# exp(acum) taken once on 32 rows, stored as bf16 and spread by a DMA for each chunk, in a hybrid decoder layer

**Profile.** How to read it: one execution, slowest core, us unless ns; L and a number is a source line. 1 busy time by engine, 2 the same in 40 slices (tenths; PEclk the granted TensorE clock), 3 DMA queues, 4 the chain that set the end, 5 groups by cost and what they waited for, 6 DMA issues and landing times.

```text
span 2478.8 us, 42906 instructions; the slowest of 8 cores (2469.7 to 2478.8 us)
## 1 busy us (share of the span) xinstructions
PE 2328.1 (94%) x17248; PEld 1448.0 (58%) x17248; DVE 1119.1 (45%) x1876; ACT 911.5 (37%) x1452; POOL 269.4 (11%) x502
## 2 busy tenths in 40 slices
PE   5999999999997789999999999999999999999996
PEld 3555656555564455555566566666666666666664
DVE  3511755737455657767741374233213311331258
ACT  4543654636545766556654232100110011001133
POOL 1010211101110121111000000000000000000102
PEclk9999999999999899999999999999999999999998
DMA  8223435334442367898656664444444444444533
GB/s 230 88 37 62 85 59 94 65 71 81 70 84 47 56 133 153 176 205 194 164 113 136 129 147 72 69 71 75 69 73 73 68 74 71 70 76 69 91 54 145
DMA packets 163187, 241.60 MB, mean 97 GB/s; under 512 B 34064, under 2 KB 110608, under 8 KB 162992
## 3 DMA queue, kind: packets, MB, share of 16 engines
q0 software_dynamic: 38448, 131.71, 33.4%
q1 hardware_dynamic: 123392, 105.67, 15.5%
q10 hardware_dynamic: 1152, 1.48, 0.2%
HBM read 333.47 MB, written 37.05 MB: 149 GB/s over the span
## 4 chain that ended last, share of the span: by engine, by line
PE 82%; DVE 7%; ACT 7%; issue 3%; DMA 1%; DVEq 0%; ACTq 0%; SPq 0%
PE ps L637 29%; PE ps L1888 19%; PE ps L1906 18%; PE ps L1875 5%; PE ps L614 2%; PE ps L662 2%; PE ps L691 1%; DVE arena L1463 1%; DMA arena<-xp 1%; PE ps L723 1%; ACT arena L1147 1%; PE ps L851 1%; DVE arena L1457 1%; PE ps L1916 1%; ACT L1089 1%
## 5 line engine op out<-in xcount | busy, mean ns | idle before, releaser
L637 PE MATMUL ps<-arena 128*128 128x364 bf16 (+4 forms) x6048 | 987.4, 319 | 10.3 <-DVE arena L1213 5.4
L637 PEld LDWEIGHTS ps<-arena 128*128 128x128 bf16 (+1 forms) x6048 | 579.2, 98 | 357.9 <-issue 40.0
L1888 PE MATMUL ps<-arena 128*128 128x364 bf16 (+1 forms) x3072 | 475.6, 317 | 0.0
L1906 PE MATMUL ps<-arena 128*128 128x364 bf16 x2816 | 435.8, 317 | 0.0
L1888 PEld LDWEIGHTS ps<-arena 128*128 128x128 bf16 x3072 | 300.2, 98 | 174.9 <-issue 0.6
L1906 PEld LDWEIGHTS ps<-arena 128*128 128x128 bf16 x2816 | 274.7, 98 | 160.5
L1954 ACT ACTIVATE arena<-ps 128x728 f32<-128x728 f32 (+1 forms) x128 | 72.9, 622 | 753.2 <-PE ps L1888 753.2
L2014 DVE TENSOR_TENSOR arena<-arena 128x1088 bf16<-128x1088 f32 x64 | 82.6, 1291 | 379.6 <-ACT arena L1954 379.6
L2030 DVE TENSOR_TENSOR arena<-ps,arena 128x728 f32<-128x728 f32 x112 | 79.7, 747 | 249.1 <-PE ps L1906 249.1
L1570 POOL DMA_DIRECT2D arena<-w_in x72 | 39.7, 552 | 839.2 <-PE ps L637 613.2
L1875 PE MATMUL ps<-arena 128*128 128x364 bf16 (+1 forms) x768 | 120.4, 320 | 3.5 <-ACT arena L1112 3.5
(11 more groups left out here) (227 smaller groups left out, 2199.3 us busy)
## 6 DMA issues: line engine op xcount, KB each, us to landing
arena<-w_in POOLq DMA_DIRECT2D x72, 512.0 KB, 6.9
arena<-w_up POOLq DMA_DIRECT2D x64, 512.0 KB, 5.5
arena<-w_down POOLq DMA_DIRECT2D x64, 512.0 KB, 5.5
arena<-ac_dram SPq DMA_DIRECT2D x32, 512.0 KB, 7.9
s_ssd<-arena SPq DMA_DIRECT2D x16, 1024.0 KB, 8.4
arena<-w_out POOLq DMA_DIRECT2D x32, 512.0 KB, 6.4
arena<-xm SPq DMA_DIRECT2D x12, 728.0 KB, 11.1
arena<-xr SPq DMA_DIRECT2D x16, 544.0 KB, 3.7
```

Of the source, the lines that this page charges most:

```text
L637: i = e.matmul(out, lhsT=wt[:, kc, :], rhs=xn[:, kc, c0:c0 + n], start=kc == 0, stop=kc == 15)
L1888: m = e.matmul(bks[:, ti, 0:nt], lhsT=sl[:, kc, :], rhs=hpT[:, kc, t0:t0 + nt], start=kc == 0, stop=kc == 15)
L1906: m = e.matmul(bks[:, ti, 0:nt], lhsT=sl[:, jc, :], rhs=hbuf[:, jc, t0:t0 + nt], start=jc == 0, stop=jc == 15)
```

**Starting point.**

| what | value |
|---|---|
| times of 3 runs, us | 2483.69, 2562.41, 2484.03 |
| profiled execution: own time; span of the slowest core, us | 2480.48; 2478.8 |
| granted TensorE clock, all cores | 0.985 to 0.986 |
| busy: PE, DVE, ACT, POOL, us | 2328.1, 1119.1, 911.5, 269.4 |
| chain that ended last: PE, DVE, ACT | 82%, 7%, 7% |
| window 360 to 640 us: PE busy, ACT busy, DMA share | 266.64, 147.64, 0.42 |
| window 640 to 920 us: PE busy, ACT busy, DMA share | 234.39, 167.31, 0.41 |
| ACT L1074 (exp of seg) waiting for DVE L1313, 215 to 850 us | 29.7 us in 13 waits |
| queue q1 (the SyncE queue): packets, MB, share of 16 engines | 123392, 105.67, 15.5% |

**Reference program.**

```python
acum = jnp.cumsum(dtc * A, axis=2)                       # per chunk, token, head
seg  = acum[:, :, :, None, :] - acum[:, :, None, :, :]
lmat = jnp.exp(jnp.where(causal[None, None, :, :, None], seg, -jnp.inf))
...
y_diag = jnp.einsum('bcijgr,bcjgrp->bcigrp', m, xr)
...
y_off = jnp.einsum('bcign,bcgrpn->bcigrp', Cc, h_starts) * jnp.exp(acum).reshape(b, nc, chunk, G, R)[..., None]
return (y_diag + y_off).reshape(b, L, H, P), h_final
```

**Modification.** Once, ahead of the rounds with chunks, ScalarE takes exp of `acum` on 32 partitions into `eab` ([32, 1024], bf16), and it is stored to `eo_dram`. For each of the 32 prompt chunks a DMA reads 8 rows of 128 values from there and spreads them to 128 partitions straight into `Eo`. ScalarE's exp for each chunk is gone, and VectorE waits for the DMA in its place.

```diff
+    eo_dram = dscr("eo_dram", [32, 1024], BF16)
...
+        EO_OUT, EO_IN = sem("exp_acum_stored", 16), sem_ring("exp_acum_loaded", 2)
...
+        eab = A.alloc([32, 1024], BF16)
...
                     if t < 2:
                         w.wait_ge(DV, "seg", 3, 4)
-                        w.wait_ge(AC, "eo", 3, 4)
...  act_dt_decay
             e.activation(out=eac, in_=acum[:, c0:c0 + 64], func=AF.Exp).then_inc(*AC.ev("eac"))
+            e.activation(out=eab, in_=acum[:, NPRE:NPRE + SQ0], func=AF.Exp).then_inc(*AC.ev("eab"))
...  act_chunk_exp
-            if c < 8:
-                w.wait_ge(RB_IN[chunk_no(g, c) % 2], "rb", g, c)
-                e.activation(out=Eo[s], in_=Rbs[rb_place(g, c)], func=AF.Exp).then_inc(*AC.ev("eo", g, c))
             w.wait_ge(DV, "seg", g, c)
             e.activation(out=Lm[s][0:q, :, 0:q], in_=seg[0:q, :, 0:q], func=AF.Exp).then_inc(*AC.ev("lm", g, c))
...  dve_first_x, first chunk
                 w.wait_ge(EA_OUT, "ea")
+                w.wait_ge(EO_OUT, "eo")
...  dve_chunk_pre
             if c < 8:
-                w.wait_ge(AC, "eo", g, c)
+                w.wait_ge(EO_IN[chunk_no(g, c) % 2], "eo", g, c)
                 e.tensor_tensor(out=Eo[s], in0=Eo[s], in1=Cs[g % 2][:, c0:c0 + 128].unsqueeze(1).to_broadcast([128, 8, 128]), op=MUL).then_inc(*DV.ev("csc", g, c))
...  sp_dt
+            w.wait_ge(AC, "eab")
+            e.dma_start(out=eo_dram, in_=eab).then_inc(*EO_OUT.ev("eo"))
...  sp_rb
                 w.wait_ge(DV, "seg", *before)
-                if before[1] < 8:
-                    w.wait_ge(AC, "eo", *before)
...
+        def sp_eo(e, w, g, c):
+            before = two_before(g, c)
+            if before:
+                w.wait_ge(PE, "y", *before)
+            e.dma_start(out=Eo[chunk_no(g, c) % 2], in_=eo_dram[8 * g:8 * g + 8, 128 * c:128 * c + 128].partition_broadcast(128)).then_inc(*EO_IN[chunk_no(g, c) % 2].ev("eo", g, c))
...  mix_sp
                     if n == 2:
                         sp_rb(e, w, p - 1, 0)
                         sp_rb(e, w, p - 1, 1)
+                        sp_eo(e, w, p - 1, 0)
+                        sp_eo(e, w, p - 1, 1)
+                    if n in POST_N[p][0:6]:
+                        sp_eo(e, w, p - 1, POST_N[p].index(n) + 2)
```

**Outcome.** About level: a run takes 0.23% less time than it did.

| | before | after |
|---|---|---|
| median, us | 2483.69 (13 runs) | 2476.55 (13 runs) |
| ratio, 95% interval | | 0.9977, [0.9969, 0.9985] |
| profiled execution: own time; span of the slowest core, us | 2480.48; 2478.8 | 2476.98; 2475.4 |
| granted clock, mean over cores and runs | 0.9855 (20 runs taken later beside two of the experiments; 0.9853 in 23 others) | 0.9833 (12 runs) |
| ACT busy, us | 911.5 | 882.8 |

The kernel is 0.23% faster by the ratio, which is 5.7 us, and 7.1 us by the medians; the forecast was 2479 us, 5 us faster. The ratio compares only runs in which no die was slowed down, the medians take in all runs. The page of after: part 1, and two queues of part 3.

A forecast was written before the change was run, and what follows sets the result against it. TensorE was taken as the bound from about 220 to 840 us. From 2484 us, 6 us of shorter waits off and 1 us for the exp on 32 rows added gave about 2479 us, range 2470 to 2489.

The forecast's parts named there:

- the place that was followed in the timeline: Exp runs at 590.64, everything behind it on ScalarE is late by 1.04 us, and TensorE stands 2.02 us for L992.
- What bounds the stretch: From about 220 to 840 us TensorE bounds, busy 266.64 and 234.39 of 280 us; only ScalarE work it awaits counts.
- The convolution outputs: TensorE loses 12.6 us to late ScalarE for these; some 9 waits for L992 should each fall by 1 us.
- The gates: TensorE loses 12.1 us ahead of the gates; a few waits fall, with the convolution's giving 9 to 11 us at best.
- VectorE's waits: Part of the 9 to 11 us gain comes back as TensorE's waits for VectorE, so 6 us is kept.
- The exp on 32 rows: One added exp on the path, about 1 us, since TensorE waits for ScalarE just behind it.
- The loads: 32 loads of 256 KB, about 16% on a DMA share of 0.42, arrive in time; if late, about 2545 us.
- the 24 us of the place that was read: Slack of a new load: it may start at 574.65, its reader starts at 598.97, 24 us later.

**Why the prediction was right, and where a step of it missed.**

**The main cause.** The kernel became 6 to 7 us faster (ratio 0.9977 [0.9969, 0.9985], medians 2483.69 and 2476.55 us) because ScalarE no longer has an exp of 1.04 us ahead of results that TensorE waits for. From 215 to 850 us the waits for the convolution outputs fell from 12.6 to 7.7 us, and those for VectorE's copy ahead of the output matmuls from 5.9 to 3.1 us; in the place that was followed in the timeline the wait fell from 2.02 to 1.07 us. Up to 680 us the waits explain the gain whole: between the same two instructions TensorE waits 14.9 us instead of 23.2 and is 8.3 us faster. With the exp taken out and nothing put in its place the same waits fell (8.3 and 4.1 us) and the kernel took 2477.1 us, as with the whole change. With the exp put back, of real data or of a constant, the waits came back (13.9 us for the convolution outputs in both) and it took 2494.85 and 2494.06 us.

**What bounds the stretch.** That TensorE bounds it and only the part of ScalarE's time that it waits for can be won held: 33.4 us of exps went, and TensorE gained 10.7 us by 850 us.

**The convolution outputs.** The forecast took 1 us off each of some 9 waits, before a deduction. The trace has 4.9 us for all nine: three fell by 0.94 us, about a whole exp, three by 0.70, and three, of 0.80 us, did not fall at all. So this term was mis-sized by nearly half.

**The gates.** "A few of the gates'" waits, those of the gate matmuls for ScalarE's tanh of the gate before, were to fall as well, and they did: on core 3 the four between 750 and 820 us went from 12.2 to 8.3 us (10.3 with the exp taken out and nothing put in its place), and from 215 to 1300 us the fall is 0.5 to 4.1 us over the eight cores.

**VectorE's waits: the step that missed.** The prediction expected part of the gain to come back as waits for VectorE, and kept 6 us of 9 to 11 for that reason. Nothing came back. TensorE's waits for VectorE fell on core 3: from 5.9 to 3.1, from 3.9 to 3.4 and from 2.6 to 2.2 us, 3.7 us in all. With the exp taken out and nothing put in its place the first of them fell as well (5.9 to 4.1 us), so the work of VectorE that TensorE waits for had itself stood behind ScalarE's.

**The exp on 32 rows.** Forecast about 1 us on the path: it takes 1.04 us, TensorE's one wait behind it rose from 2.6 to 3.6 us, and TensorE is 1.0 us behind at 260 us.

**The loads.** That they arrive in time was right, but two numbers in the argument were not. Each packet was priced at 50 ns, the queue's mean, which gave 16% more DMA share in the stretch. The queue's time grew by (17.4% x 2475.4 - 15.5% x 2478.8) x 16 = 744 us for 33328 packets, 22 ns each. Its share rose by 2 points of the span, and from 16.7% (core 5) to 22.6% (core 4) between 200 and 850 us, 6 points. The Trainium skill, page "DMA: Bandwidth & Descriptors", section "Specifications", asks for transfers of 512 bytes or more for full rate; the trace agrees, with a median of 18 ns for a packet of 256 bytes on q1 and 27 ns for one of 512, so two small ones take a third more than one large. But no engine waited for these loads, so the rule costs nothing in this kernel. And the loads were set beside the 7.4 us of the `Rbs` loads, as having half their bytes: they landed in 13.2 us, at worst 25.3. What saved the step is the slack, and it is smaller than the 24 us of the place that was read: from the issue of such a load to the instruction that reads it there are 22.8 us in the median and 14.7 at least, and on one core a load landed only 1.9 us ahead of its reader. No wait of VectorE for such a load is in the trace of any core. The loads put alone on top of the kernel before, with its exp unchanged, left the waits for the convolution outputs at 12.8 us; the kernel took 2485.47 us (ratio 1.0018 [0.9998, 1.0037]). So no cost of the loads is shown, and one of a us or two isn't excluded.

**Where the rest of the gain went.** The prediction had no term for the clock. TensorE is 10.7 us ahead at 850 us and 3.7 us at 1300, in the median of the cores. The median core isn't waiting more there: between the same two weight loads its waits are 34.6 us before and 34.5 after (core 3: 34.6 and 36.8). What differs is the granted clock; the windows view of core 3, before and then after:

```profile
1180.00:1190.00 10.00, 8.64 (x71) 5.13 (x68) 9.24 (x18) 4.99 (x7) 1.26 (x3) 1.00 0.30 54
```

```profile
1180.00:1190.00 10.00, 8.10 (x55) 4.42 (x51) 6.86 (x14) 4.05 (x6) 1.37 (x3) 0.83 0.78 167
```

The same place in core 3's timeline, before (matmuls of L637) and then after (L640):

```profile
1190.19 0.38 PE L851 MATMUL ps<-arena 64*128 64x128 bf16 x4 [1.41 <-DVE arena L1403]
1190.50 2.55 PE L637 MATMUL ps<-arena 128*128 128x347 bf16 x16
```

```profile
1185.21 0.48 PE L854 MATMUL ps<-arena 64*128 64x128 bf16 x4 [1.75 <-DVE arena L1404]
1185.63 4.06 PE L640 MATMUL ps<-arena 128*128 128x347 bf16 x16
```

The same 16 matmuls take 4.06 us instead of 2.55, behind a wait of 1.75 us instead of 1.41: half the clock, 1.2 of 2.4 GHz, for part of them. In the median of the cores the clock is at the lower level for 6.8 us between 850 and 1300 us before, and for 19.6 us after (20.5 between the same weight loads); half of the difference is 6.4 to 6.9 us, nearly all of the 7.0 that were given back. It isn't one execution's chance: the mean granted clock over the runs is 0.9853 to 0.9855 before and 0.9833 after, and it was 0.9833 as well with exp and loads both left out. So the loads aren't needed for it. Why small shifts of the work upstream let the clock fall more often is open.

**The size.** 5 us was forecast, and 5.7 (by the ratio) to 7.1 us (by the medians) measured. But the parts were off in both directions: the nine waits gave 4.9 us and not 9, VectorE's waits gave 3.7 us where a loss was expected, and the clock took back about 7 us for which there was no term. That the total came out near the forecast is in good part luck.

**What stays open.** An exp put back into the changed kernel cost about 17 us, over twice what taking it out had won, and all of it stands at 850 us already, where TensorE is 7.1 us behind the kernel before instead of 10.7 us ahead of it. Waits are 14.0 us of it: between the same weight loads TensorE waits 25.5 us instead of 14.9 from 215 to 680 us, and 31.2 instead of 27.8 from there to 850. The lost overlap of two exps is among it (1.13 us from start to start instead of 0.94). Up to 5 us are lower clock: 10.2 us at the lower level between 200 and 700 us, where the median core of the changed kernel has none. Not settled is why the clock fell, here and behind the chunks. Nor is it how much the place of ScalarE's work matters beside its amount: 24 instructions of the exp's size, added to the changed kernel at the exp's old place or behind the convolution outputs, gave 2486.89 and 2486.9 us.

**What to carry to other kernels.**

Price the work taken off a side engine by the waits of the bounding engine that have it ahead of them, one by one: 33.4 us of ScalarE were worth 10.7 us of TensorE's time here by the end of the chunks, and 24 instructions of that size, added back, made TensorE wait 8.9 us longer at the old place and 6.6 us longer behind the outputs that it waits for, with the same time of the kernel in the end. A side engine that is relieved can also shorten the waits for the engines behind it. A function of data that is the same on every partition can be taken once on few rows and spread by DMA, and its loads make nobody wait as long as their slack covers the queue (13.2 us median to landing for 256 KB, with 14.7 us from issue to reader in the tightest place), not their own bytes. Follow a fixed instruction through both traces, and count waits between fixed instructions too: a window fixed in time took in a wait of 3.69 us after the change that it had left out before, and so hid that the others had shrunk.

**What the runs showed of the hardware.**

- Two exps of 128x1024 back to back start 0.94 us apart though each takes 1.04; with a semaphore wait for the first between them it was 1.13 in the place that was read. The Trainium skill, page "ScalarE: Activation LUTs", section "What ACT_TABLE_LOAD costs", has an ACTIVATE with immediate scale and bias at 186 ns + 0.833 ns per column and an overlap of about 93 ns; an estimate from it, 186 + 853 = 1039 ns, agrees with the trace's 1.04 us, and on 32 partitions it was 1039 ns too.
- The exp on 32 rows takes as long as one on 128, so the change trades 32 of them for one.
- A load of 256 KB in 256-byte packets, issued beside one of 512 KB in 512-byte packets on the same queue, landed later than it on every core: the medians are 9.9 to 13.8 us against 6.2 to 9.7. The other's landing rose on five of the eight cores, on core 4 from 6.7 to 9.7 us.
